# Attention's values as stationary weights in alternating column halves, with two PSUM banks that change places every four steps

**Profile.** The page is one execution under the profiler, slowest core; times in us unless marked ns, Lnnn a source line. Parts: engine busy times, 40 slices in busy tenths (PEclk is TensorE's granted clock), DMA queues, the critical chain, the costliest instruction groups (busy, mean ns, idle before and its releaser), DMA issues.

```text
span 3294.0 us, 39617 instructions
## 1 busy us (share of the span) xinstructions
PE 3078.0 (93%) x16496; PEld 2574.0 (78%) x16496; DVE 1736.0 (53%) x2555; ACT 1145.6 (35%) x2003; POOL 388.2 (12%) x330
## 2 busy tenths in 40 slices
PE   5999999899998999998999998999778999999996
PEld 3998877788976988877798876776556888887885
DVE  7124467767665133577757634999554233333344
ACT  2222466653322222557653322233332111112232
POOL 0042023421000060024320000000000000000000
PEclk7999999899999999999999998999689999999998
DMA  5111100000242111100000121110032111112112
GB/s 228 47 45 48 51 30 1 1 1 14 90 152 88 45 52 36 54 20 1 1 13 2 63 97 39 29 50 22 1 108 66 52 51 45 47 49 80 50 47 74
DMA packets 50706, 163.85 MB, mean 50 GB/s; under 512 B 8272, under 2 KB 11872, under 8 KB 48480
## 3 DMA queue, kind: packets, MB, share of 16 engines
q1 hardware_dynamic: 50528, 161.33, 14.6%
HBM read 144.53 MB, written 16.78 MB: 49 GB/s over the span
## 4 chain that ended last, share of the span: by engine, by line
PE 78%; DVE 9%; ACT 8%; issue 2%; DMA 1%; POOL 0%; SPq 0%; DVEq 0%; ACTq 0%; POOLq 0%
PE ps L357 73%; PE ps L372 6%; ACT e L375 3%; DVE at_nm L941 2%; ACT pt L375 1%; DMA wa<-ada 1%; DVE acc_mod L384 1%; DVE x L384 0%; DVE na_s L934 0%; ACT na_k L375 0%; ACT stk L375 0%; DVE na_q L384 0%; DVE na_kl L384 0%; ACT na_s L375 0%; DMA w_raw<-w_out 0%
## 5 line engine op out<-in xcount | busy, mean ns | idle before, releaser
L375 ACT ACTIVATE w_hi<-w_raw 128x1024 fp32r<-128x1024 f32 (+3 forms) x155 | 150.4, 971 | 841.7 <-PE ps L357 817.4
L378 DVE TENSOR_TENSOR w_lo<-w_raw,w_hi 128x1024 fp32r<-128x1024 f32 (+3 forms) x155 | 176.5, 1139 | 435.3 <-ACT w_hi L375 435.0
L375 ACT ACTIVATE e<-ps,at_nm 128x1024 f32<-128x1024 f32 x224 | 249.4, 1114 | 356.6 <-DVE at_nm L941 329.1
L357 PE MATMUL ps<-h_hi,w_hi 128*128 128x512 f32 x1040 | 329.1, 398 | 45.6 <-DVE h_lo L378 23.5
L357 PE MATMUL ps<-w_hi,h_hi 128*128 128x512 f32 (+3 forms) x1024 | 356.8, 348 | 2.5 <-ACT lat_sq L375 1.7
L357 PE MATMUL ps<-w_lo,h_hi 128*128 128x512 f32 (+3 forms) x1024 | 354.1, 346 | 0.0
L357 PE MATMUL ps<-w_hi,h_lo 128*128 128x512 f32 (+3 forms) x1024 | 354.0, 346 | 0.0
L941 DVE TENSOR_REDUCE at_nm<-ps 128x1 f32<-128x1024 f32 x224 | 268.7, 1217 | 138.9 <-PE ps L357 137.9
L357 PE MATMUL ps<-h_lo,w_hi 128*128 128x512 f32 x1040 | 323.0, 392 | 0.0
L357 PE MATMUL ps<-h_hi,w_lo 128*128 128x512 f32 x1040 | 322.4, 391 | 0.0
L357 PE MATMUL ps<-stk,stk 96*128 96x512 f32 x832 | 256.8, 428 | 20.9 <-ACT stk L375 14.2
(11 more groups left out here) (352 smaller groups left out, 5172.8 us busy)
## 6 DMA issues: line engine op xcount, KB each, us to landing
wa<-ada SPq DMA_DIRECT2D x16, 1536.0 KB, 7.3
w_raw<-w_up SPq DMA_DIRECT2D x44, 512.0 KB, 3.5
w_raw<-w_out SPq DMA_DIRECT2D x24, 512.0 KB, 4.4
x_all<-x SPq DMA_DIRECT2D x24, 512.0 KB, 2.9
wd<-w_down SPq DMA_DIRECT2D x44, 256.0 KB, 2.6
na_bias<-na_bias SPq DMA_DIRECT2D x12, 768.0 KB, 4.2
x<-xT SPq DMA_DIRECT2D x16, 512.0 KB, 7.8
w_raw<-w_g SPq DMA_DIRECT2D x16, 512.0 KB, 3.5
```

The costliest lines, as they stand in the source:

```text
L357: return pe.e.matmul(out, lhsT, rhs, start=start, stop=stop)
L375: return act.e.activation(out, in_, func, **kw)
L378: return dve.e.tensor_tensor(out, a, b, op)
```

**Old kernel.**

- median of three runs: 3294.17 us
- the profiled execution: 3295.75 us, span 3294.0 us
- TensorE products busy: 3078.0 us (93%)
- TensorE weight loads busy: 2574.0 us (78%)
- VectorE busy: 1736.0 us (53%)
- ScalarE busy: 1145.6 us (35%)
- GpSimd busy: 388.2 us (12%)
- chain that ended last: TensorE 78%, VectorE 9%, ScalarE 8%

**Computes.**

```python
o = softmax(q @ k.T) @ v            # every head; v is 1024 x 64
# na: a query tile of 128 sees 4 or 5 key tiles, with a bias; mla: all 8 key tiles
# diff: P = softmax(q1 @ k1.T) - lam * softmax(q2 @ k2.T); o = rms_norm(P @ v) * (1 - lam_init)
y = concat([o_mla * silu(g_mla), o_na * silu(g_na), o_diff * silu(g_diff)]) @ w_out
x = x + gate * y
```

**Modification.** The values (128 keys x 64) become stationary and the turned weights stream, 128 queries at a time. Even key tiles write PSUM partitions 0 to 63, odd ones 64 to 127, so that one step leaves two half sums, one above the other, in 128 columns of a bank. Four steps fill a bank; outputs go to bank 6 for four steps, then to bank 7, and side parts go to the other of the two. After four steps ScalarE (VectorE for `diff`) copies the bank to SBUF, and TensorE multiplies it, as four stationary 128x128 blocks, with a 128x64 matrix of two stacked identities (`fold`), which adds the half sums and turns them back to 128 queries x 64, into the bank of the side parts. VectorE moves that out, half a head at a time, and GpSimd gates two turns later than before. Side parts stand before the weighing for two turns and behind it for two. Three `m_` vectors, `minus_half` and the order of loops are adapted.

```diff
         def pe_weigh(l, i):
...
-            if q == 0:
-                claim(6)
-                if kind == "mla":
-                    pe.wait_ge(*v_scaled.by(l, NT - 1))
+            if q == 0 and kind == "mla":
+                pe.wait_ge(*v_scaled.by(l, NT - 1))
+            if q % 4 == 0:
+                claim(out_bank(i))
             pe.wait_ge(*copied(l, i))
             for j in range(n):
-                last = mm(ps[:, 6, q * HV:(q + 1) * HV], turned_weights(i)[:, j * P:(j + 1) * P],
-                          v[:, t0 + j, hd * HV:(hd + 1) * HV], j == 0, j == n - 1)
+                last = mm(ps[64 * (j % 2):64 * (j % 2) + HV, out_bank(i), (q % 4) * P:(q % 4 + 1) * P],
+                          v[:, t0 + j, hd * HV:(hd + 1) * HV], turned_weights(i)[:, j * P:(j + 1) * P], j < 2, j >= n - 2)
             last.then_inc(*weighed.done(l, i))
-            if q == NT - 1:
-                bank_free[6] = o_moved.by(l, i // NT)
+            if q % 4 == 3:
+                bank_free[out_bank(i)] = out_copied(l, i // NT, q // 4)
+        def out_copied(l, H, n):
+            return (o_dve if HEADS[H][0] == "diff" else o_act).by(l, H, n)
+        def out_copy_waits(e, l, H, n):
+            e.wait_ge(*weighed.by(l, NT * H + 4 * n + 3))
+            if n or H:
+                e.wait_ge(*folded.by(l, H if n else H - 1, 1 - n))
+        def act_out_copy(l, H, n):
+            out_copy_waits(act, l, H, n)
+            fn(out_place(H)[:, :], ps[:, 6 + n, :], ACT.Copy).then_inc(*o_act.done(l, H, n))
+        def dve_out_copy(l, H, n):
+            out_copy_waits(dve, l, H, n)
+            dve.e.tensor_copy(out_place(H)[:, :], ps[:, 6 + n, :]).then_inc(*o_dve.done(l, H, n))
+        def pe_fold(l, H, n):
+            bank = put_side("fold", l, H, n)
+            if (H, n) == (0, 0):
+                pe.wait_ge(*consts_in.by("all"))
+            pe.wait_ge(*out_copied(l, H, n))
+            for c in range(4):
+                last = mm(ps[:, bank, c * HV:(c + 1) * HV], out_place(H)[:, c * P:(c + 1) * P], fold[:, :])
+            last.then_inc(*folded.done(l, H, n))
+            bank_free[bank] = o_moved.by(l, H, n)
...
-        def dve_finish(l, H):
+        def dve_finish(l, H, n):
...
-            tt(out, src, rs[:, half, :, 0:1].to_broadcast([P, NT, HV]), ALU.mult).then_inc(*o_moved.done(l, H))
+            tt(out, src, rs[:, half, four, 0:1].to_broadcast([P, 4, HV]), ALU.mult).then_inc(*o_moved.done(l, H, n))
...
-        def side_bank(hd, n):
-            return 6 if (hd, n) == (0, 0) else 7
+        side_bank, free_bank = {}, [7]
+        def out_bank(i):
+            return 6 + (i % NT // 4 if i >= 0 else 0)
+        def put_side(*part):
+            side_bank[part] = 6 if part[0] == "na" and part[2:] == (0, 0) else free_bank[0]
+            claim(side_bank[part])
+            return side_bank[part]
...
         def pe_attention(l):
...
-            for i in range(N_STEP + 3):
+            for i in range(N_STEP + 7):
+                free_bank[0] = 13 - out_bank(i - 3)
                 if i < N_STEP:
                     pe_scores(l, i, (0,))
+                if folded_at(i):
+                    pe_fold(l, *folded_at(i))
                 if kind_of(i - 2):
                     pe_turns(l, i - 2)
                 if kind_of(i) == "diff":
                     pe_scores(l, i, (1,))
-                next(beside, None)
+                if i % 4 < 2:
+                    next(beside, None)
                 if kind_of(i - 3):
                     pe_weigh(l, i - 3)
+                if i % 4 >= 2:
+                    next(beside, None)
+            free_bank[0] = 7
+        def folded_at(i):
+            if i % 4 != 2 or i < NT + 2:
+                return None
+            return i // NT - 1, i % NT // 4
+        def out_of_four(i):
+            if i % 4 != 3 or i < NT - 1:
+                return None
+            return (i // NT, 0) if i % NT == 7 else (i // NT - 1, 1)
```

**Effect.** New time over old: 1.0242, so slower.

The changed kernel takes 3371.32 us (median of four runs, 3367.83 to 3373.55) against 3293.09 us before: a ratio of 1.0242, interval 1.0212 to 1.0272. The profiled execution has a span of 3369.8 us, 75.8 us more than before.

What follows compares the result with a forecast made beforehand. TensorE was taken to bound attention, with VectorE and ScalarE sharing the pace in diff. Mla 58 us less perhaps 10 of waits, diff 20, na 25 lost again, less a few us, made about 62 us: 3232 us, range 3190 to 3285.

Steps and rivals of the forecast that it cites:

- a few at the ends: Attention as a whole: copies and a later last head were to cost a few us.
- the column halves overlap: Mla weighing: neighbouring instructions use different array halves, an estimated 50 ns each at full clock; 1.90 us becomes 0.8 to 1.0.
- another set of products in alternating column halves: The 64 instructions multiplying kl_tok by v_tok, 128 columns each: 5.88 us, 92 ns each at a granted clock of 0.50.
- the bank waits in na: Na, at each change of banks: outputs need the bank the side part just took; loses as much as the 25 us gained.
- the price of its products: Folding: 8 fp32 products per head, 16 instructions at the old price, 1.9 us per head, 0.24 us per step.
- 20 us of gain to diff: The 64 diff steps: about 0.3 us gained each, 20 us together, since VectorE and ScalarE come to the fore.
- the gain of the weighing: Mla steps: faster weighing, after folding and shape changes, gains about 0.6 us each, 96 steps 58 us, waits taking perhaps 10.
- 0.1 us for changes of the array's shape: Each step: changing the array's shape twice may cost 0.1 us, an estimate.
- 0.24 us for a step's share of folding: Each step: its part of a head's folding, 1.9 us per head, costs 0.24 us.
- the forecast's way to a slower kernel: 128-row fp32 weights in column halves do not overlap: weighing gains 40 us at most, folding costs 60, bank waits 30; slower 0.10.

**Why the prediction was wrong.**

The prediction was a gain of 62 us, to 3232 us; the change costs 78 us. The main cause of the loss is waiting for banks that three users share, and the half clock that TensorE is granted behind the longer waits. The users are the outputs, the side parts (transposes and projections that prepare later heads) and the folds (the products that add the two half sums and turn them back). With the banks kept fixed (and the copies ahead of the side parts) and the folds moved within their turn, and all the arithmetic of the change kept, the kernel took 3281.95 us instead of 3371.32 us: 89 us, more than the whole loss.

The forecast missed by 139 us, in two steps. It put the waits for shared banks at 25 us, all of them in na, where their removal gave back 89 us. And it put what the change gives without these waits at 87 us (mla 48, diff 20, na 25, less a few at the ends), where 11 us were left when they were gone (mla 17, diff 5, na -5, ends -5). By these numbers, either step alone would have left the kernel near its time before; with both it is slower.

- **Right: the column halves overlap.** The prediction took 0.8 to 1.0 us for a weighing in mla, from another set of products in alternating column halves. It is 1.02 us from its start to the next product's, 64 ns per instruction, where the form of before took 1.70 us. That is 1.67 times as fast. The Trainium skill, in "TensorEngine Tiling (Array Packing)", section Theoretical Speedup, gives up to two times for a dimension of 64 or less; the trace agrees, short of the bound, with 1.67.
- **The first step that failed: the bank waits in na.** The prediction said that na gains 25 us and loses "as much" to bank waits, some 2 us per head. It lost 60.8 us net, and with both kinds of wait removed its stage fell by 55.7 us (360.0 to 304.3), more than twice the price that the forecast gave them. A side part enters a bank one turn before the outputs change to it, and ScalarE and VectorE need from 469.91 to 473.69 us to read it, while TensorE has only scores and transposes, 2 us, to do meanwhile. The exchange alone, put on the products of before, cost 65 us, and left na at 361.4 us, where the changed kernel has 360.0 and the kernel before 299.2.
- **A term that was missing: the clock.** The prediction put nothing down for it. Eight waits of 2.4 to 2.5 us cost 20 us by themselves and an estimated 23 us more behind them, since 23 products that take 3.55 us at a granted clock of 1.00 took 6.47 us at 0.50. With products that nobody reads put in the waits the kernel was 20 us faster. The Trainium skill, in "TensorE: Matmul & The Clock Gate", section What's actually happening, says that the throttled clock is the default and that activity releases it; the runs agree, with 0.50 behind a wait without work and 1.00 where the wait was filled.
- **The other term that was missing: the folds' own bank.** The prediction gave folding the price of its products, and 20 us of gain to diff. A fold needs the side bank right after a side part. The folds of diff waited 0.8 to 2.6 us each (23.1 us over 16 folds), one of them ran at a granted clock of 0.54 behind its wait, and the diff stage lost 25.9 us. Moved to right ahead of the weighing, the folds of diff waited 1.7 us in all, and the kernel fell from 3371.32 to 3323.73 us.
- **The second step that failed: the gain of the weighing.** It was right in kind and three times too large in mla. 58 us less 10 us of waits were forecast, 16.7 us came. The forecast took 1.90 us for the weighing before, which is the length of its row; the next product starts after 1.70 us, so the weighing saved 0.68 us and not 0.9. The 0.1 us for changes of the array's shape (0.12) and the 0.24 us for a step's share of folding (0.94 us every four steps) came as forecast. That leaves 0.32 us per step, 31 us in all. In na, where a step was to gain 0.6 us and pay 0.34, a weighing of 8 instructions fell by 0.22 us (0.81 to 0.59), and folding takes that back. The other 14 us in mla went to waits for VectorE, as far as its rows show: TensorE is idle for 3.7 us more in each layer's mla stage, 7 us in all, and the clock of 0.91 over 40 us of each layer costs another 7 us, an estimate from these rows. No run takes these two apart from the rest. The weight loads on either side of the weighing now show 0.17 us without work each. The Trainium skill, in "TensorEngine Tiling (Array Packing)", section Key Properties, says that a change of the tiling mode drains TensorE; that agrees with these gaps.
- **Near by luck: the forecast's way to a slower kernel.** It named column halves that do not overlap, with 3345 us. The kernel is slower, but they do overlap; the bank waits, which it had at 30 us, were the loss.
- **What the change is worth without the waits**: 11 us (ratio 0.9963). Mla gives 17.1 us and diff 4.6 us, na costs 5.1 us, and some 5 us go ahead of and behind these stages. In diff a step was to gain 0.3 us and gained 0.07 us. VectorE is busy there for 130 of 162 us and ScalarE for 113; that they limit the gain fits these shares, but no run shows it.

What stays open: the two parts of the first fix, fixed banks and earlier copies, were not tried apart, and the waits that remain in mla were not removed.

**What to carry to other kernels.**

When two users exchange a PSUM bank, look for the last reader of the one that leaves, and count the time of its whole chain on the slower engines against the work that TensorE has until the other one claims the bank. Price a wait on TensorE with the clock behind it: here 2.5 us of idle time cost 5.4 us. Take the time of a group of products from its start to the next product's start: here 1.70 us, where its row said 1.90 us. A new user of a shared bank belongs at the point of the turn that is farthest behind the last one, which here was a move of two lines worth 48 us alone, and 47 us on top of the fixed banks.

**What the runs showed of the hardware that was not expected.**

- Ten more products of 512 columns in each wait made the kernel faster, 3371.32 to 3351.14 us, and in the stretch read behind them the granted clock was 1.00 instead of 0.50.
- fp32 weights of 64 columns over all 128 rows, in alternating column halves, run at 64 ns per instruction with 128 columns streaming, at a granted clock of 1.00 (1.02 us for 16); 128-column weights with 64 columns streaming took 106 ns (1.70 us for 16).
